# Ordering the 64-row fp32 matmuls of a mixer by accumulation group instead of across the two halves of TensorE

**Trace summary.** How to read it: one execution, slowest core, us unless ns; L and a number is a source line. 1 busy time by engine, 2 the same in 40 slices (tenths; PEclk the granted TensorE clock), 3 DMA queues, 4 the chain that set the end, 5 groups by cost and what they waited for, 6 DMA issues and landing times.

```text
span 2002.2 us, 40875 instructions
## 1 busy us (share of the span) xinstructions
PE 1949.9 (97%) x15562; PEld 1918.9 (96%) x15562; DVE 1357.5 (68%) x2490; ACT 1100.8 (55%) x2178; POOL 1086.2 (54%) x807
## 2 busy tenths in 40 slices
PE   5999999999999999999999999999999999999997
PEld 5999999998889999999999999999988899999997
DVE  7976687487345886577678757865763559766874
ACT  4664566536234565466656646663542356645662
POOL 3675566632115576566766656675321166755673
PEclk9999999999889999999999999999998999999998
DMA  3223223421211233233323333324121122332231
GB/s 136 90 100 108 90 96 97 143 85 54 88 56 64 75 106 109 93 96 102 100 80 101 101 101 101 105 88 138 64 98 43 66 80 91 100 108 91 96 112 60
DMA packets 92115, 185.65 MB, mean 93 GB/s; under 512 B 12881, under 2 KB 22769, under 8 KB 91377
## 3 DMA queue, kind: packets, MB, share of 16 engines
q1 hardware_dynamic: 84096, 170.04, 25.8%
q10 hardware_dynamic: 7824, 13.01, 1.9%
HBM read 178.09 MB, written 6.95 MB: 92 GB/s over the span
## 4 chain that ended last, share of the span: by engine, by line
PE 93%; DVE 4%; issue 1%; ACT 1%; DMA 0%; POOLq 0%; POOL 0%; DVEq 0%; ACTq 0%
PE ps L798 56%; PE ps L758 23%; PE ps L807 7%; PE ps L1027 1%; PE ps L1016 1%; PE ps L786 1%; PE ps L1210 1%; PE ps L1171 1%; PE ps L999 0%; PE ps L1196 0%; PE ps L1182 0%; PE ps L1135 0%; PE ps L778 0%; DVE h_end L1682 0%; DVE h_end L1679 0%
## 5 line engine op out<-in xcount | busy, mean ns | idle before, releaser
L798 PE MATMUL ps<-rhs,w_hi 128*128 128x272 f32 x4256 | 804.9, 288 | 0.0
L798 PEld LDWEIGHTS ps<-rhs,w_hi 128*128 128x128 f32 x4256 | 669.6, 188 | 0.6 <-DVE ssum L1869 0.2
L798 PE MATMUL ps<-rhs,w_lo 128*128 128x272 f32 x2128 | 613.9, 288 | 0.0
L646 POOL TENSOR_TENSOR w_lo<-w_raw,w_hi 128x512 fp32r<-128x512 f32 x272 | 350.8, 1294 | 251.2 <-ACT w_hi L1298 251.2
L640 POOL TENSOR_TENSOR w_lo<-w_raw,w_hi 128x1024 fp32r<-128x1024 f32 x80 | 191.1, 2390 | 418.8 <-ACT w_hi L1242 404.0
L798 PEld LDWEIGHTS ps<-rhs,w_lo 128*128 128x128 f32 x2128 | 402.2, 189 | 0.0
L798 PE MATMUL ps<-act_c,w_hi 128*128 128x272 f32 x1792 | 354.4, 289 | 1.1 <-DVE h_mid L1720 0.8
L646 POOL TENSOR_TENSOR w_lo<-s_tmp,w_hi 128x512 fp32r<-128x512 f32 x216 | 282.5, 1320 | 33.4 <-ACT w_hi L1298 33.2
L798 PEld LDWEIGHTS ps<-act_c,w_hi 128*128 128x128 f32 x1792 | 287.7, 188 | 1.8 <-DVE h_mid L1720 1.2
L758 PE MATMUL ps<-h_mid,w_hi 128*128 128x272 f32 x1600 | 283.4, 296 | 0.0
L798 PE MATMUL ps<-act_c,w_lo 128*128 128x272 f32 x896 | 258.2, 288 | 0.0
(11 more groups left out here) (290 smaller groups left out, 3246.6 us busy)
## 6 DMA issues: line engine op xcount, KB each, us to landing
w_raw<-stream SPq DMA_DIRECT2D x380, 256.0 KB, 2.9
w_raw<-stream SPq DMA_DIRECT2D x80, 512.0 KB, 3.3
g_buf<-stream SPq DMA_DIRECT2D x52, 256.0 KB, 2.7
pl_raw<-stream SPq DMA_DIRECT2D x64, 192.0 KB, 2.8
x<-xT ACTq DMA_DIRECT2D x8, 272.0 KB, 6.0
y_d<-x SPq DMA_DIRECT2D x8, 272.0 KB, 2.1
s<-s_d ACTq DMA_DIRECT2D x2, 1024.0 KB, 5.0
s_s_d<-s ACTq DMA_DIRECT2D x2, 1024.0 KB, 4.1
```

Source lines behind the costliest of these rows:

```text
L646: pool.tensor_tensor(operand(w_lo, j, half), source(op, s, half), operand(w_hi, j, half).bitcast(F32), ALU.subtract).then_inc(pool_low, 1)
L798: ins = pe.matmul(bank(s, at), w[:, k * P:(k + 1) * P], moving[:, k, side, r, :], start=fresh and k == 0 and w is hi and side == 0, stop=k ...
```

**Starting point.**

- time, median of 3 runs: 2005.55 us (2004.04 to 2006.55)
- profiled execution: 2004.04 us, its span 2002.2 us
- mean granted TensorE clock: 0.983
- PE busy: 1949.9 us (97%), x15562
- PEld busy: 1918.9 us (96%)
- DVE, ACT, POOL busy: 1357.5 us (68%), 1100.8 us (55%), 1086.2 us (54%)
- share of the chain that ended last: PE 93%, DVE 4%, issue 1%, ACT 1%
- matmuls at L1038 (`samp_s`): x64 instructions, busy 4.1 us
- matmuls at L1135 (`o`, 128 partitions): x64 instructions, busy 9.1 us
- matmuls at L1143 (`o`, 64 partitions): x112 instructions, busy 8.0 us

**Task.**

```python
# GLA, for each chunk of 64 tokens (4 heads, dk = 64, dv = 128)
b = jnp.cumsum(gc, axis=-2)
qb = qc * jnp.exp(b)
att = jnp.where(causal, jnp.einsum('bhid,bhjd->bhij', qb, kc * jnp.exp(-b)), 0.0)
o = jnp.einsum('bhij,bhjv->bhiv', att, vc) + jnp.einsum('bhid,bhdv->bhiv', qb, S)
S = jnp.exp(b_last[..., 0, :])[..., None] * S + jnp.einsum('bhjd,bhjv->bhdv', kc * jnp.exp(b_last - b), vc)

# SWA, sample tokens: 8 sequences with 128 cached keys each, 2 kv heads, head_dim 64
s = jnp.einsum('bnqhgd,bnkhd->bnhgqk', qg, k, preferred_element_type=jnp.float32) * (HEAD_DIM ** -0.5)
```

**Change tried.** In `samp_s` the loops over sequences and kv heads change places: all 8 matmuls of kv head 0 (partitions 0 to 63), then its one with the new keys, then the same for kv head 1 (partitions 64 to 127). In `o` the loop over heads becomes the outer one: for each head its matmul over 128 partitions, and right behind it those of its one or two chunks over 64 partitions. There each head's first matmul has `start=True` now, where only the first one of each bank had it. The flag `skip_group_check`, which concerns the build alone, is left out. The matmuls and their operands are the same, in the same number.

```diff
                         pe.wait_ge(m["q_set"], 1)
-                        for b in range(NB):
-                            for g in range(2):
-                                rows = slice(g * HD, (g + 1) * HD)
-                                pe.matmul(ps[:, 4 + g, 0:WIN], qz[rows, b * P:(b + 1) * P], kc[rows, b, :],
-                                          start=b == 0, stop=b == NB - 1, skip_group_check=True)
                         for g in range(2):
                             rows = slice(g * HD, (g + 1) * HD)
+                            for b in range(NB):
+                                pe.matmul(ps[:, 4 + g, 0:WIN], qz[rows, b * P:(b + 1) * P], kc[rows, b, :],
+                                          start=b == 0, stop=b == NB - 1)
                             ins = pe.matmul(ps[:, 4 + g, WIN:WIN + SAMP], qc[rows, :],
                                             kS[rows, SEQ:T], start=True, stop=True)
                         ins.then_inc(m["ss_done"], 1)
...
                         for h in range(GH):
                             pr, hh = divmod(h, 2)
-                            pe.matmul(ps[:, 6 + hh, pr * P:(pr + 1) * P], v_tok[:, i, h * P:(h + 1) * P],
-                                      attm[:, i % 2, hh, pr, :], start=pr == 0, stop=False, skip_group_check=True)
-                        for c in (2 * i, 2 * i + 1):
-                            if c == 0:
-                                continue
-                            for pr in range(2):
-                                for hh in range(2):
-                                    o = pr * P + (c % 2) * CHUNK
-                                    ins = pe.matmul(ps[:, 6 + hh, o:o + CHUNK],
-                                                    s_ring[hh * HD:(hh + 1) * HD, c % 4, pr, :],
-                                                    qG[hh * HD:(hh + 1) * HD, pr, c * CHUNK:(c + 1) * CHUNK],
-                                                    start=False, stop=c == 2 * i + 1, skip_group_check=True)
+                            at, bank = pr * P, 6 + hh
+                            pe.matmul(ps[:, bank, at:at + P], v_tok[:, i, h * P:(h + 1) * P],
+                                      attm[:, i % 2, hh, pr, :], start=True, stop=False)
+                            for c in (2 * i, 2 * i + 1):
+                                if c == 0:
+                                    continue
+                                o = at + (c % 2) * CHUNK
+                                ins = pe.matmul(ps[:, bank, o:o + CHUNK],
+                                                s_ring[hh * HD:(hh + 1) * HD, c % 4, pr, :],
+                                                qG[hh * HD:(hh + 1) * HD, pr, c * CHUNK:(c + 1) * CHUNK],
+                                                start=False, stop=c == 2 * i + 1)
                         ins.then_inc(m["o_done"], 1)
```

**Effect.** Slower: a run takes 1.1% more time than it did.

| | before | after |
|---|---|---|
| time, median | 2004.8 us (4 runs, 2000.71 to 2006.55) | 2028.68 us (4 runs, 2021.76 to 2030.99) |
| ratio | | 1.0113, 95% interval 1.0090 to 1.0137 |
| profiled execution, span | 2004.04 us, 2002.2 us | 2026.5 us, 2024.7 us |
| mean granted TensorE clock of that span | 0.983 | 0.978 |
| PE busy | 1949.9 us | 1976.8 us |

The kernel became slower, by 24 us between the medians. The lines of the changed kernel differ in number: its L1134 and L1140 are the full-array and the 64-row matmuls of `o` (L1135 and L1143 before).

What follows compares the result with a forecast made beforehand. The prediction took TensorE's nearly gapless chain in each layer's mixer as the bound; 6.3 us for `o` plus 2 us for the scores made 8.3 us, from 2005.55 to 2013.9 us, range 2005.5 to 2018.5.

Steps and rivals of the forecast that it cites:

- Where the change acts: Each layer's mixer: the chain of waits runs through TensorE with hardly a gap, so its added time should reach the end.
- Lost overlap in `o`: 64-row matmuls of `o`: about 112 ns an instruction instead of 56 ns, 3.15 us a layer, 6.3 us in all.
- Scores: Sample scores, 16 instructions on each half in turn: 3.2 us if wholly serial, 2 us counted for some running ahead.
- The added time reaches the end whole: Mixer chain: whatever TensorE takes longer reaches the end, VectorE's state updates behind it only shifted; all 8.3 us count.
- The clock, no change expected: Granted TensorE clock: 1.00 in both changed stages before, and no change of it expected.
- The rival: Alternating halves gains nothing, 56 ns being a small 64-row instruction's pace; time stays about 2005.5 us; chance 0.2 within 0.2%.

**Why the prediction was wrong: the changes between full and half-height matmuls were not in the sum.**

**The main cause.** The change made the kernel slower by 24 us (2004.8 to 2028.68 us, ratio 1.0113, 1.0090 to 1.0137), and it is the head-by-head order of the GLA output that did it: with that part alone, and the old start flags, the kernel took 2027.4 us. In that order a full-array matmul and 64-row matmuls on one half of the array stand in turn, 7 changes between full and half height in a block where there was 1. In the chain of waits (at full clock) a full block of 24 instructions went from 2.13 to 4.0 us and the first from 1.68 to 3.1 us, 14.2 us over both layers. The longer chain accounts for 13.5 us of the slowdown, and a lower granted TensorE clock, whose cause is open, for about 8 us. The sum:

| part | from | us |
|---|---|---|
| 6 more changes in each of 8 blocks | 0.165 us each, from two orders that keep the overlap of the halves: 2 more changes cost a full block 0.33 us, 4 more cost it 0.68 us | 7.9 |
| lost overlap of the two halves in `o` | a remainder, what the blocks lost beyond that: 1.87 - 0.99 = 0.88 us a full block, 0.45 us a first one | 6.2 |
| scores, one half after the other | 3.54 for 1.99 us in each layer | 3.1 |
| wait behind the third block, nearly used up | 1.9 us in each layer | -3.8 |
| lower granted clock | mean 0.9777 over nine runs for 0.9826 over 57 runs of before, at the 1.62 us for 0.001 by which the runs of before differ | 8 |

That is 21.4 us, where the means of these runs lie 22 us and the medians of four runs each 24 us apart. At equal clock (what the clock's difference costs, at 1.62 us for 0.001, taken off) the changed kernel was 14.2 us slower, where the forecast was 8.3 us more, to 2013.9 us, and reached up to 2018.5 us.

**Where the change acts: right.** The forecast had TensorE's added time reach the end of the chain, and it did, with the one exception of the third block below.

**Lost overlap in `o`, 6.3 us forecast: right.** It was reckoned as 56 ns for an instruction while the halves alternate and 112 ns on one half alone. Sixteen added instructions on one half alone took 1.73 us, 108 ns each. In the changed kernel four on one half, with a full-array matmul ahead and behind, took 0.58 us, 0.14 us and 4 x 111 ns, which leaves no overlap with the next head's.

**The changes of mode: missing, 7.9 us, the step that failed.** The forecast put four 64-row instructions at 4 x 112 ns and two full-array ones at 2 x 136 ns, 0.72 us a head, as though each went on at its own pace across the border. Measured were 0.42 + 0.58 = 1.0 us. The trace of before could have given this price. A block's first 8 of the 64-row instructions took 0.59 us and 8 further ones 0.45 us, so that going from full to half height costs 0.14 us; the forecast used only the difference, for the pace, and threw the offset away. And the 136 ns of a full-array instruction held a change too. Eight of them took 1.09 us behind 64-row matmuls (of the step `att`), but in the fourth block, where full-array matmuls of the output projection (line 758) stand right ahead, the kernel before shows

```profile
582.42 0.89 PE ps L1135 x8
```

which is 111 ns each, and 0.20 us for going from half to full height. Both directions together are 0.34 us, and the head-by-head order has three more of each in a block. The Trainium skill, "TensorEngine Tiling (Array Packing)", section "Tiling Modes", says that going over to another tiling mode drains the engine while going from tile to tile in one mode doesn't; the traces agree in the time, with 0.165 us a change of mode on the mean, and none between the halves: four instructions over both took 0.37 us, hardly more than the 0.36 us of two on one.

**Scores, 2 us of 3.2 counted: too small.** For the scores, one kv head after the other, the forecast allowed 1.2 us for one half running ahead of the other. It read this from score matmuls of 256 columns with four instructions on each half and from key-value matmuls on 64 by 64 parts of the array, neither of which gives a number for it. Here 16 stood on one half, and 3.54 / 32 = 111 ns an instruction leaves no overlap at all. With 8 instructions of `o` on one half and then 8 on the other, part of it was left: 1.53 us, between 1.04 us for alternating and 1.87 us for the loss of it all (0.14 us and 16 x 108 ns).

**The added time reaches the end whole: wrong by 3.8 us, to the good.** The forecast was right that VectorE's state updates behind the blocks are only shifted. But behind the third block TensorE had waited 2.1 us in each layer before the change, for ScalarE's copy of that block, which was late for another reason; 0.22 us was left. So 1.9 us of the third block's own lengthening were free there, and nothing of the other blocks'. Orders that made the blocks longer by 0.34, 0.49 and 0.67 us left a wait of 1.78, 1.62 and 1.44 us.

**The clock, no change expected: wrong by about 8 us.** The two stretches looked at, the scores and a block of `o`, were at 1.00 before, but the mixer around them was not: 0.93 on the mean in 1550 to 1600 us of the second layer, and 0.69 there after the change, while the same part of the first layer read 0.81 in both traces. What lowers it is open. The 13 runs with the head-by-head order had 0.973 to 0.981, all but two of them below the 0.980 to 0.986 of before. Adding as much full-array work ahead of the blocks (0.9822), as much work on one half (0.9839), or as many changes with the halves overlapping (0.9871) did not lower the mean below the 0.9826 of before by more than its runs differ. What remains is the combination, short one-sided runs between full-array pairs, or where the half-clock stretches come to lie in the mixer; no run here separates these.

**The rival, that alternating the halves gains nothing and the time stays: wrong.** With the order of the scores changed alone, so that their halves no longer alternate, the time was 3.1 us longer at equal clock.

**What to carry to other kernels.**

In fp32 stages of small matmuls like these, count the borders between matmuls that use all rows of the array and those that use half of them, and pay for each (0.165 us here); then ask which instructions can overlap across the halves, and whether a full-array one stands between them. Where borders can't be avoided, put the matmuls of one kind together and let the halves alternate inside. A change of a few microseconds can hide behind the granted clock: the 3.1 us of the new order of the scores did not show in the median of ten runs (2003.52 us, with 2005.37 us before), but did when runs were compared at equal clock.

**What the runs showed of the hardware.**

- A change between full-array and 64-row fp32 matmuls costs 0.165 us on the mean at full clock, 0.14 us from full to half height and 0.20 us back, and the price adds up (2 more: 0.33 us, 4 more: 0.68 us; 3 times a full-array matmul and a pair of 64-row ones, with 6 borders: 3 x 0.79 us with the matmuls themselves).
- One half of the array alone takes 108 ns for an instruction of 64 columns and 111 ns for one of 128, so a short one is hardly cheaper; both halves in turn take 56 ns for 64 columns; the full array takes 111 ns for 128.
- The overlap reaches over runs of 4 instructions a half whole (0.60 us for 8, 0.59 us alternating), over 8 in part (1.53 us for 16, 1.04 us alternating) and not over 16 (3.54 us for 32, 1.99 us alternating).
- The mean granted clock of unchanged code wanders from 0.980 to 0.986 between runs, which is 9 us of time. Over the variants its mean went from 0.9752 (`o` head by head) to 0.9871 (added matmuls with seven changes a block).
